# Transposes by DMA, zero-padded sample queries and a table multiplied on VectorE in a hybrid attention and retention step

### What does this kernel compute?

```python
h = rmsnorm(x, norm_g) @ w_in                      # 1024 -> 6144 columns
qa, ka, va, za, qb, kb, vb, zb, ga, gb = split(h)
# branch A: differential attention, 4 heads, two 64-wide halves c of q and k
s = einsum('bqhcd,bkhcd->bhcqk', qa, ka) * 64 ** -0.5 - slope * abs(q_pos - k_pos)
p = softmax(where(k_pos // 64 <= q_pos // 64, s, -inf))
oa = (p[:, :, 0] - lam * p[:, :, 1]) @ va          # sample: keys = 4096 cached + 64 own
# branch B: retention, 4 heads, chunks, per-head decay, a running state
ob = (qb @ kb.T * d_intra) @ vb + cross(qb, state)
# output
oa = rmsnorm(oa, subln_g) * (1 - lam_init) * silu(za)
ob = rmsnorm(ob) * silu(zb)
y = x + (sigmoid(ga + b0) * (oa @ w_oa) + sigmoid(gb + b1) * (ob @ w_ob)) @ w_out
```

### What does the change do?

Four things. The transposes of cached keys, retention keys and gated outputs become transposing DMAs issued by SyncE, from row buffers in free memory; their TensorE steps, evictions and PSUM banks go, and the planner counts 1.5 us on SyncE and 2.5 us to landing for one of retention keys. The sample queries are stored with zeros in the other half, so that one 128-row matmul per head gives both halves' scores. The bias table becomes a table of factors, multiplied onto the diagonal block of the exponentials by VectorE (`mask`) before the values. The sub-norm gain is multiplied into `Woa` rather than at the eviction, and some weights of the last stage are loaded at other points.

```diff
-        T[:, h, :] = np.where(later, NEG, np.where(same & (p > q), 2.0 * SLOPES[h] * (q - p), 0.0))
+        T[:, h, :] = np.where(later, 0.0, np.where(same & (p > q), np.exp(2.0 * SLOPES[h] * (q - p)), 1.0))
...
+MASK_US = 0.35
+TURN_DMA_US = 1.5
+TURN_LANDS_US = 2.5
...
-            base += [("rv", b), ("rt", b), ("rz", b), ("rs", b), ("ru", b)]
+            base += [("rv", b), ("rz", b), ("rs", b), ("ru", b)]
...
-            for u2, j2 in groups[k + 2] if k + 2 < len(groups) else ():
-                if u2[0] == "s" and u2[1] < 8 and j2 == 0:
-                    for i in range(2):
-                        put(("ct", u2[1], i))
+            for ahead, what in ((3, "turn_keys"), (0, "load_keys")):
+                for u2, j2 in groups[k + ahead] if k + ahead < len(groups) else ():
+                    if u2[0] == "s" and u2[1] < 8 and j2 == 0:
+                        self.add(what, u2[1])
...
 # TensorE
-            for step, pair, pt in group:
-                u, j = step
-                if u[0] == "p" and j >= TILES[u[1]][0]:
-                    diagonal(step, pair).then_inc(up("scores_mm", "s_mm", u, j), 1)
...
                 for h in range(4):
-                    for c in range(2):
-                        ins = e.matmul(two[c][:, h * 64:h * 64 + 64], lhsT=kcT[j // 2][64 * c:64 * c + 64, j % 2, h, :],
-                                       rhs=qT_s[64 * c:64 * c + 64, h, :], start=(h == 0), stop=(h == 3),
-                                       skip_group_check=True)
+                    ins = e.matmul(two[0][:, h * 128:(h + 1) * 128], lhsT=kcT[j // 2][:, j % 2, h, :], rhs=own_q(h),
+                                   start=(h == 0), stop=(h == 3), skip_group_check=True)
...
-            need("exp", u, j)
+            need("masked" if Plan.masked(u, j) else "exp", u, j)
...
 # VectorE
+        def mask(step, pt):
...
+            e.wait_ge(*at("exp", u, j))
+            if u[0] == "p":
+                c0 = unit_keys(u, j)[0]
+                part = p[:, 0:768].rearrange("p (c n) -> p c n", c=2)[:, :, c0:c0 + 128]
+                ins = e.tensor_tensor(out=part, in0=part, in1=Ttab[:, u[2], :].unsqueeze(1).to_broadcast([128, 2, 128]),
+                                      op=ALU.mult)
...
+        def norm_gain(i):
+            e.wait_ge(*at("w", "oab", 0, i))
+            e.tensor_scalar(out=Woa[i], in0=Woa[i], scalar1=gsub, scalar2=None, op0=ALU.mult
+                            ).then_inc(up("gsub_w", "gsub_w", i), 1)
...
 # GpSimd, at the first merge gate (the gate loads stood in rz of block 16 before)
             if state["gate"] == 1:
                 e.wait_ge(*at("ro_mm", 16))
-                e.wait_ge(*at("gated_a", normed_order[-1]))
-                e.wait_ge(*at("obT", 15))
+                for u in gated_order[-3:]:
+                    e.wait_ge(*at("oaT", u))
+                for b in (15, 16):
+                    e.wait_ge(*at("obT", b))
+                load_gate(1)
+                for i in range(2):
+                    load(("w", "oab", i, 1), (Woa, Wob)[i][1], half_cols((w_oa, w_ob)[i], 1))
+                load_gate(2)
+                load_gate(3)
...
 # SyncE
+        def turn_keys(g):
+
+            e.wait_ge(*at("kc", g))
+            for i in range(2):
+                if g:
+                    e.wait_ge(*at("s_mm", ("s", g - 1), 2 * i + 1))
+                e.dma_start_transpose(out=kcT[i].rearrange("p b h k -> p (b h) k"),
+                                      in_=kc[:, 2 * i:2 * i + 2, :].rearrange("p b c -> p (b c)")
+                                      ).then_inc(up("kcT%d" % i, "kcT", g, i, by=16), 16)
+
+        def rk(b, bk):
+            nt = blk_info(b)[1]
+            e.wait_ge(*at("khat", b))
+            if b:
+                e.wait_ge(*at("rs_mm", b - 1))
+            e.dma_start_transpose(out=kbT.rearrange("p (h t) -> p h t", h=4)[:, :, 0:nt], in_=khat[0:nt, :]
+                                  ).then_inc(up("kbT", "kbT", b, by=16), 16)
+
+        def gated_a(u):
+            e.wait_ge(*at("gated_a", u))
...
+            e.dma_start_transpose(out=oaT[:, u[2], c0:c0 + 128 * n].rearrange("p (m t) -> p m t", m=n),
+                                  in_=rows_a[rows_slot[u]][:, 0:128 * n]
+                                  ).then_inc(up("oaT%d" % rows_slot[u], "oaT", u, by=16), 16)
+
+        def gated_b(b):
+            c0, nt = blk_info(b)
+            e.wait_ge(*at("gated_b", b))
+            e.dma_start_transpose(out=obT[:, :, c0:c0 + nt], in_=rows_b[b % 2] if b else gate_s[1][0:NS, :]
+                                  ).then_inc(up("obT%d" % (b % 2 if b else 2), "obT", b, by=16), 16)
```

More of the change, by code:

```diff
@@ L263, in estimate @@
         at = lambda *key: made.get(key, 0.0)
-        if kind in ("scores", "values", "finish"):
+        if kind in ("scores", "mask", "values", "finish"):
             return self.estimate_attention(kind, *args)
@@ L306, in inputs @@
         kind, b = f[0], f[1]
-        keys = {"rt": [("rk", b)], "rs": [("rt", b), ("rq", (b + 1) // 2, 3)], "ru": [("rv", b), ("rk", b)],
-                "ro": [("rs", b), ("state", b)], "rb": [("gated_b", b + f[-1] - 1)],
-                "oa": [("gated_a", "sf" if b == 0 else ("p", (b + 1) // 3, 3))]}
+        keys = {"rs": [("turned_k", b), ("rq", (b + 1) // 2, 3)], "ru": [("rv", b), ("rk", b)],
+                "ro": [("rs", b), ("state", b)]}
         return [self.made.get(key, 0.0) for key in keys.get(kind, [])]
@@ L315, in estimate_attention @@
             return self.estimate_scores(args)
+        if kind == "mask":
+            made["exp", *args[0]] = on("dve", MASK_US, made["exp", *args[0]])
+            return
         u, j = args[0] if kind != "finish" else (args[0], 0)
@@ L329, in estimate_scores @@
             on("pe", TURN_US / len(group), made.get(("pair", pair), 0.0))
-            tabled = u[0] == "p" and j >= TILES[u[1]][0]
-            done = on("pe", 0.12 if u[0] == "s" else 0.055 * self.blocks(u, j) + (0.11 if tabled else 0.0))
+            done = on("pe", 0.12 if u[0] == "s" else 0.055 * self.blocks(u, j))
             made["exp", u, j] = made["pair", pair] = on("act", 1.1 if u[0] == "s" else 0.26 + 0.214 * self.blocks(u, j), done)
@@ L364, in middle @@
         whole_fill = sum(cost(f) for f in base) + 17 * self.PE_US["za"]
-        self.clock = {"pe": 0.0, "act": 0.0, "dve": 0.0, "pool": 0.0}
+        self.clock = {"pe": 0.0, "act": 0.0, "dve": 0.0, "pool": 0.0, "sp": 0.0}
         self.made = {}
@@ L368, in middle @@
         filled = stepped = 0.0
-        heads_left = {t: 4 for t in range(len(TILES))}
         def step(*s):
@@ L389, in put @@
                 self.add("load_gates0")
-            if f[0] not in ("oa", "rb", "ct"):
-                filled += cost(f)
+            filled += cost(f)
         def emit(item):
@@ L400, in emit @@
             elif kind == "gated_b":
[L401 to L404, removed]
-            else:
[L406 to L409, removed]
+                self.on("sp", TURN_DMA_US, self.made["gated_b", u])
+            else:
+                self.on("sp", TURN_DMA_US, self.made["gated_a", u])
         def ready(item):
@@ L433, in wait @@
             bk = 6 + self.nbank["f"] % 2
-            late = FLOAT_US if f[0] in ("oa", "rb") else 0.0
-            return max([self.made.get(("bank", bk), 0.0)] + [x + late for x in self.inputs(f)]) - self.clock["pe"]
+            return max([self.made.get(("bank", bk), 0.0)] + self.inputs(f)) - self.clock["pe"]
         def put_next(limit):
@@ L464, in score, with mask @@
             step("scores", *[(s, (2 * k + i) % 2, (2 * k + i) % 3) for i, s in enumerate(groups[k])])
+        def mask(k):
+            for i, (u, j) in enumerate(groups[k]):
+                if self.masked(u, j):
+                    step("mask", (u, j), (2 * k + i) % 3)
         def fill(inputs):
@@ L488, in middle @@
                 fill(lambda: [self.made["exp", u, j] for u, j in group] + self.values_inputs(*group[0]))
+                mask(k)
                 settle()
                 score(k + 1)
+            else:
+                mask(k)
             for i, (u, j) in enumerate(group):
@@ L508, in middle @@
         first_gates = [(self.gate_order()[i], i) for i in range(2)]
-        first_of_b = OUT_TILES[self.PASSES[0][0][0]][0]
         while base or floats or later or gates:
[L511 to L514, removed]
             if not put_next(0.1):
@@ L523, in middle, with masked @@
                     else:
-                        self.behind_gate, floats = floats, []
+                        put(floats.pop(0))
                 elif not put_next(3.0):
                     self.clock["pe"] = min(ready(x) for x in later) + LATER_US if later else self.clock["pe"] + 1.0
+    @staticmethod
+    def masked(u, j):
+        return u == ("s", 8) or u[0] == "p" and j >= TILES[u[1]][0]
     @staticmethod
@@ L677, in _write_program @@
     Wgate = [Wz, Wrq, Wrk, Wrv]
-    Woa = [Wv[:, 0:4, :], Wrz[:, 0:4, :]]
-    Wob = [Wv[:, 4:8, :], Wrz[:, 4:8, :]]
```

(150 more changed lines are left out.)

88 lines of the change are left out of this document (24 added, 64 removed).

### What does the profiler show before the change?

The page is one execution under the profiler, slowest core; times in us unless marked ns, Lnnn a source line. Parts: engine busy times, 40 slices in busy tenths (PEclk is TensorE's granted clock), DMA queues, the critical chain, the costliest instruction groups (busy, mean ns, idle before and its releaser), DMA issues.

```text
span 732.6 us, 17061 instructions; the slowest of 8 cores (724.7 to 732.6 us)
## 1 busy us (share of the span) xinstructions
PE 673.9 (92%) x5442; PEld 387.9 (53%) x5442; DVE 354.2 (48%) x985; ACT 377.1 (51%) x738; POOL 220.9 (30%) x585
## 2 busy tenths in 40 slices
PE   3969998889999998999999899998999999999997
PEld 1434554456565655656564565554444445666643
DVE  2575776425455554556646566564222233222243
ACT  3456665487677768766766766672332200333200
POOL 2054543613151421424232243344222201222210
PEclk9999999999999999999999999999999999999999
DMA  8947997596140404404040300019910069600024
GB/s 164 171 142 178 207 240 160 108 163 105 20 59 3 58 9 53 60 2 59 3 58 3 66 3 2 1 27 156 207 30 1 1 186 265 196 1 1 1 101 145
DMA packets 40777, 62.50 MB, mean 85 GB/s; under 512 B 19121, under 2 KB 21297, under 8 KB 39922
## 3 DMA queue, kind: packets, MB, share of 16 engines
q0 software_dynamic: 23136, 25.33, 25.1%
q1 hardware_dynamic: 17554, 36.08, 16.0%
HBM read 68.77 MB, written 17.83 MB: 118 GB/s over the span
## 4 chain that ended last, share of the span: by engine, by line
PE 70%; DVE 8%; ACT 7%; issue 7%; DMA 5%; POOL 2%; DVEq 0%; SPq 0%; ACTq 0%; POOLq 0%
PE psall L807 13%; PE psall L1068 8%; PE psall L1074 8%; PE psall L1089 8%; PE psall L1101 8%; PE psall L937 7%; PE psall L835 5%; PE psall L897 4%; PE psall L976 3%; ACT TMP L1204 3%; DMA v_p<-TMP 3%; DMA OAB<-x_p 2%; ACT KVQ L1139 1%; PE psall L879 1%; PE psall L962 1%
## 5 line engine op out<-in xcount | busy, mean ns | idle before, releaser
L1204 ACT ACTIVATE TMP<-psall,consts 128x768 bf16<-128x768 f32 (+2 forms) x204 | 159.7, 831 | 34.3 <-PE psall L879 19.0
L1604 DVE SCALAR_TENSOR_TENSOR TMP<-TMP,psall 128x512 f32<-128x512 f32 (+2 forms) x80 | 47.4, 594 | 115.7 <-PE psall L1089 57.0
L835 PE MATMUL psall<-WA,XNT 128*128 128x512 bf16 (+1 forms) x432 | 95.3, 385 | 5.2 <-DVE XNT L1342 4.4
L807 PE MATMUL psall<-WB,XNT 128*128 128x512 bf16 (+1 forms) x432 | 93.9, 367 | 4.3 <-ACT WA L1250 1.6
L1811 POOL TENSOR_TENSOR KVQ<-TMP 128x512 bf16<-128x512 f32 (+2 forms) x40 | 43.1, 1077 | 148.1 <-DVE TMP L1604 148.1
L937 PE MATMUL psall<-KVQ,TMP 128*128 128x129 bf16 x1088 | 84.8, 221 | 3.2 <-DVE TMP L1553 1.6
L1276 ACT ACTIVATE TMP<-psall,consts 128x512 f32<-128x512 f32 (+2 forms) x40 | 24.6, 615 | 105.2 <-PE psall L1068 75.6
L937 PEld LDWEIGHTS psall<-KVQ,TMP 128*128 128x128 bf16 x1088 | 65.4, 98 | 23.7 <-issue 19.1
L835 PEld LDWEIGHTS psall<-WA,XNT 128*128 128x128 bf16 (+1 forms) x432 | 40.2, 103 | 50.9 <-issue 12.8
L897 PE MATMUL psall<-KVQ 64*128 64x384 bf16 (+2 forms) x408 | 54.2, 310 | 8.4 <-ACT TMP L1204 6.2
L807 PEld LDWEIGHTS psall<-WB,XNT 128*128 128x128 bf16 (+1 forms) x432 | 37.6, 99 | 40.9 <-issue 6.3
(11 more groups left out here) (166 smaller groups left out, 1093.8 us busy)
## 6 DMA issues: line engine op xcount, KB each, us to landing
OAB<-x_p SPq DMA_DIRECT2D x15, 512.0 KB, 10.9
y_p<-KVQ SPq DMA_DIRECT2D x24, 256.0 KB, 2.2
KVQ<-x_p SPq DMA_DIRECT2D x9, 512.0 KB, 5.6
k_p<-TMP SPq DMA_DIRECT2D x16, 256.0 KB, 3.1
v_p<-TMP SPq DMA_DIRECT2D x16, 256.0 KB, 6.5
WB<-w_in POOLq DMA_DIRECT2D x16, 256.0 KB, 8.7
WA<-ck POOLq DMA_DIRECT2D x8, 512.0 KB, 6.0
WA<-cv POOLq DMA_DIRECT2D x8, 512.0 KB, 8.3
```

Of the source, the lines that this page charges most:

```text
L807: ins = e.matmul(dst, lhsT=XNT[:, kc_, c0:c0 + nt], rhs=Wt[:, kc_, cols], start=(kc_ == 0), stop=(kc_ == 7))
L835: ins = e.matmul(dst, lhsT=XNT[:, c, c0:c0 + nt], rhs=Wt[:, c, cols], start=(c == 0), stop=(c == 7))
L1204: ins = e.activation(out=p[:, 0:768].rearrange("p (c n) -> p c n", c=2)[:, :, c0:nq], in_=two[:, :, c0:nq], func=AF.Exp, bias=btab[:, col: ...
L1604: e.scalar_tensor_tensor(out=u[i][:, 0:n], in0=th[i][:, 0:n], scalar=1.0, in1=banks[4 * half + 2 + m][:, 0:n], op0=ALU.add, op1=ALU.mult). ...
```

### How fast was the old version?

| what | value |
| --- | --- |
| time, median of 3 runs | 728.53 us (728.45 to 731.1) |
| the profiled execution, its own time | 734.2 us |
| its span on the slowest core | 732.6 us (cores: 724.7 to 732.6) |
| granted TensorE clock, mean of each core | 0.993 to 1.0 |
| TensorE matmul busy | 673.9 us (92%) |
| VectorE, ScalarE, GpSimd busy | 354.2, 377.1, 220.9 us |
| chain that ended last, by engine | TensorE 70%, VectorE 8%, ScalarE 7%, issue 7%, DMA 5% |

### What happened to the run time?

Slower: a run takes 5.8% more time than it did.

The changed kernel takes 771.91 us (median of 4, 770.17 to 774.45) against 729.09 us before (728.45 to 731.1): ratio 1.0582, 95% interval 1.055 to 1.0615. It is 43 us slower; 698 us was forecast.

A forecast was written before the change was run, and what follows sets the result against it. TensorE was taken to bound the kernel between 205 and 500 us. Removed matmuls of 40.4 us less 1.1 for sample scores gave about 39 net; 728.5 - 39 + 9 of waits = 698 us, range 682 to 728.

The forecast's parts named there:

- fit into its idle half: Between 205 and 500 us: 64-odd table multiplications, about 0.35 us each, fit into VectorE's idle time (busy 32.0 of 60 us).
- 9 us for all new waits together: Allowance for TensorE waiting on DMAs before retention scores, cached keys and gates, on the multiplication, and on late gate weights.
- full clock: From 260 to 320 us TensorE was read as busy 55.5 of 60 us at full clock; no slowdown was priced.
- TensorE does set the time: Between 205 and 500 us TensorE bounds the kernel, so removing its work shortens the span nearly one for one.
- the strongest way to end slower: At 17 retention blocks transposing DMAs land 4 us late: 68 us against 39, about 757 us; slower overall 0.18.
- 40.4 us of removed matmuls: Diagonal table matmuls 14.6, transposes of gated outputs 10.5, cached keys 8.7 and retention keys 6.6 us leave TensorE.
- The sample scores: Half as many matmuls of 128 rows, at 68 ns against 30 ns each, cost about 1.1 us more in all.
- 14.6: Microseconds of diagonal table matmuls leaving TensorE, scaled from 12.8 us for 112 of 128.

### Why was the prediction wrong?

**The main cause.** The multiplication of the diagonal exponentials by a table on VectorE makes TensorE wait, for the most part because it stands in VectorE's queue behind the evictions of filler matmuls and other steps. Added alone to the kernel before it took the time from 729 to 772 us, as slow as the whole change (771.9 us). The change without it, with the table added on TensorE as before, took 722.9 and 723.6 us.

**The step that failed.** The prediction said that the 64-odd multiplications, about 0.35 us each, "fit into its idle half", VectorE's, and it allowed 9 us for all new waits together. The duration was nearly right (0.425 us); the conclusion did not follow. Much of VectorE's idle time in the middle is time in which it waits, in the order of its queue, for something else, often the filler of that very moment: it stood 69.5 us until the tanh of filler came. The values waited 31.1 us in 26 places for multiplications, and once 1.9 us for that of the sample frames' own block, while VectorE waited at the multiplications only 5.9 us for exponentials. With 5.2 us for a late gate weight and 1.2 us for a transposing DMA that makes 39 us of new waits where 9 were allowed. In 18 of the 26 places the multiplication started 0.5 us or more after the last exponential before it had ended. Queuing each multiplication ahead of the filler's evictions, with the same work, cut the 31.1 us to 2.7 and the time to between 735 and 741 us. The planner laid its filler anew for that kernel, so how much of the gain is the place alone is not shown. A share of busy time tells whether work has room on an engine, and not when it is done.

**What was left out.** The prediction took full clock for granted. TensorE's granted clock has two levels, 1.0 (2.4 GHz) and 0.5 (1.2 GHz). In the changed kernel it fell from the first to the second between 436 and 437 us, behind one wait of 1.9 us and one of 0.5 us, and eight filler matmuls that take 1.89 us at the first then took 3.57 us, at 439.7 us. The mean fell from 0.993 or more to between 0.949 and 0.962. TensorE's busy time therefore rose by 2.5 us although close to 30 us of matmuls had gone: what the removed work gave, the slower clock took. Filling the waits with 20.4 us of matmuls that nothing reads, with all other steps in the same order, raised the clock to 0.977 to 0.984 and took 13 us off. The Trainium skill, "TensorE: Matmul & The Clock Gate", Part 1, says that the array runs at 1.2 GHz after it has been idle and at 2.4 GHz when it has been busy; the runs agree in direction, with about 0.95 where the waits stood idle and 0.98 where most of them were filled. The waits are not all of it: with the multiplication alone on the kernel before, at the same 30 us of waits for it, the clock fell only to 0.973 to 0.986. Whether the rest is the smaller number of matmuls or the transposing DMAs was not tried.

**The accounting.** In the profiled executions the span grew by 38.0 us (the one before was, at 734.2 us, 5 us above the median): TensorE's time without a matmul by 35.5 (58.7 to 94.2) and its busy time by 2.5. In the first, 33.0 are the waits for the multiplication and 5.2 one wait for a merge-gate weight, which the change loads later; what else TensorE waited for shrank by some 3 us. The clock of 0.66 from 550 to 560 us, around the wait for the weight, goes with it. The last stage grew by 8.3 us in all. That the later load is the cause there is read from the trace and was not tried alone; in the kernel with the multiplication alone, where these loads stayed in their old places, TensorE has no such wait in that stage.

**What was right.** TensorE does set the time (72% of the chain that ended last in the changed kernel), and the fear that was named as the strongest way to end slower, DMAs that land 4 us late before each retention block, did not come true: they landed 2.4 us after issue at the median, and TensorE waited once, 1.2 us, for the first of them, which took 11.7 us. The Trainium skill, "Advanced Engine Details and Errata", section "X-Bar Transpose (TRN2)", says that transposing DMAs are as fast as plain ones; in landing time the trace comes near to that, with 3.3 us at the median for the transposes of cached keys, 256 KB each, and 2.4 to 3.9 us for plain stores of 256 KB.

**What was over-sized even so.** The 40.4 us of removed matmuls were too many. They were added up from busy times of groups, each taken as what the group occupies TensorE; but groups overlap in the pipeline. In the trace before, from 145 to 570 us, the busy times of all groups of matmuls add up to 467 us, while TensorE is busy for 397. With each moment counted once, the removed groups come to about 30 us, whether an overlap is given to the earlier matmul or to the later. The sample scores cost about 2 us more and not 1.1 (6.0 us before, 8.2 in the change with the table left on TensorE). That kernel shows what the rest of the change is worth. By the prediction's terms 40.4 - 14.6 - 1.1 = 24.7 us of work had gone; its busy time is down by 13.6 us (673.9 to 660.3), its time without a matmul up by 2.3 (58.7 to 61.0, with 5.1 us for the late gate weight), at a clock of 0.979 to 0.988 against 0.993 to 1.0. In the medians only about 6 us were gained (722.9 and 723.6 against 729).

### What carries over to other kernels?

Before work is moved to an engine with idle time, look at what stands ahead of it in that engine's queue at the moment it is needed: here filler that hid one wait on TensorE put its eviction in front of the operation that TensorE needed next. Where such an operation must go onto an engine that works its queue in order, queue it ahead of work that waits for other engines, let the filler cover it, and look at what this makes late in turn. Price matmuls that are taken away, and waits that are added, at the clock that will be granted afterwards. Before the busy times of groups of matmuls are added up as savings, compare the sum over all groups with the engine's own busy time.

### What did the runs show of the hardware?

Adding matmuls that nothing reads made a kernel faster: 342 of them, 20.4 us of TensorE's time, took it from 771.9 to 758.5 us, while the mean granted clock rose from about 0.95 to 0.98 and the other matmuls took some 20 us less. And 128-row matmuls on zero-padded queries did not pay: 8.2 us for 128 in the change with the table left on TensorE, at the same mean duration of 219 ns as other matmuls of this size before, against 6.0 us for 256 64-row ones of the old form, each moment counted once.
